# Later rests, earlier gelus and more unsplit tiles in the expert mixer of a two-layer trunk

## What was changed

The rest of a split tile whose ring place held an unsplit one is made by VectorE at two tiles ahead of its use and not at four; all rests keep their order. ScalarE does a tile's gelu ahead of the next coefficient and round, not behind them. In the part at tile 208 the bodies go from DDND to DNDN: of its 32 tiles 16 are unsplit, where it was 8.

```diff
-    Phase(208, 8, "vvvv", "DDND", (1, 1, 1, 1), None, 0, 2, 3, (1, 1, 1, 1)),
+    Phase(208, 8, "vvvv", "DNDN", (1, 1, 1, 1), None, 0, 2, 3, (1, 1, 1, 1)),
...
+RESTS_AT, _at = {e: [] for e in range(N_START, SEQ_TILES)}, 0
+for _e in range(N_START + SPLIT, SEQ_TILES):
+    if KIND[_e] == "D":
+        _at = max(_at, _e - 2 if KIND[_e - RING] == "N" else _e - SPLIT)
+        RESTS_AT[_at].append(_e)
...
 act.wait_ge(tile_used, val(i, 4, E0 + e + 1 + SPLIT))
+if stage.what[k] == "u":
+    act.activation(buf4[:, stage.uq % 2, ...], bank[(6, 5)[n % 2]][:, 0:TL], ACT.Gelu)\
+       .then_inc(gelu_done, 1)
+    n += 1
 if k in own and not last:
     coef_hi(i + 1, k)
...
 if target is not None and target[k] != "N":
     round_tile(l, e + SPLIT, it=i)
-if stage.what[k] == "u":
-    act.activation(buf4[:, stage.uq % 2, ...], bank[(6, 5)[n % 2]][:, 0:TL], ACT.Gelu)\
-       .then_inc(gelu_done, 1)
-    n += 1
...
-if e + SPLIT < SEQ_TILES and KIND[e + SPLIT] == "D":
-    rest(e + SPLIT)
+for x in RESTS_AT[e]:
+    rest(x)
```

More of the change, by code:

```diff
@@ L999, in body @@
                             act.wait_ge(tile_used, val(i, 4, E0 + e + 1 + SPLIT))
+                            if stage.what[k] == "u":
+                                act.activation(buf4[:, stage.uq % 2, bass.ds(val(i, stage.n_u, stage.u0 + n), 1), :]
+                                               .rearrange("p o t -> p (o t)"), bank[(6, 5)[n % 2]][:, 0:TL], ACT.Gelu)\
+                                   .then_inc(gelu_done, 1)
+                                n += 1
                             if k in own and not last:
@@ L1006, in body @@
                                 round_tile(l, e + SPLIT, it=i)
-                            if stage.what[k] == "u":
-                                act.activation(buf4[:, stage.uq % 2, bass.ds(val(i, stage.n_u, stage.u0 + n), 1), :]
-                                               .rearrange("p o t -> p (o t)"), bank[(6, 5)[n % 2]][:, 0:TL], ACT.Gelu)\
-                                   .then_inc(gelu_done, 1)
-                                n += 1
                     if stage.vq is not None:
```

## The program it belongs to

```python
q = (xb @ wq).reshape(P, PEER_HEADS, 2, D_HALF)
s = jnp.einsum('phcd,ckd->phck', q, sk)
sv, si = lax.top_k(s, PEER_TOPK)
...  # the 16 best of 16 x 16 pairs give eidx and, by a softmax, gate
ue = eu[eidx]                     # 128 x 128 experts, one neuron each
ve = ev[eidx]
act = gelu(jnp.einsum('phkd,pd->phk', ue, xb))
return jnp.einsum('phk,phkd->pd', gate * act, ve)
```

## Where the time went without the edit

| | before |
|---|---|
| median time of 3 runs | 2879.59 us |
| the profiled execution: time, span | 2876.98 us, 2875.1 us |
| PE busy | 2562.9 us (89%) |
| DVE busy | 2201.5 us (77%) |
| ACT busy | 877.7 us (31%) |
| mean granted TensorE clock | 0.939 |
| DVE idle ahead of rests (L2025) | 169.8 us, 169.3 of it behind ScalarE's rounds |
| TensorE idle ahead of one-hot products (L1497) | 147.9 us, 147.0 of it behind VectorE's gates |

### One profiled run, no edit

One profiled execution on the slowest core, in us unless ns is written; L12 is line 12 of the kernel. 1 busy time (PEld: TensorE's weight loads), 2 busy tenths in 40 slices (PEclk: granted clock), 3 DMA queues, 4 the chain that ended last, 5 costly groups with the idle time before them and its releaser, 6 DMA issues.

```text
span 2875.1 us, 55108 instructions
## 1 busy us (share of the span) xinstructions
PE 2562.9 (89%) x21740; PEld 2016.4 (70%) x21740; DVE 2201.5 (77%) x4401; ACT 877.7 (31%) x1447; POOL 1121.0 (39%) x699
## 2 busy tenths in 40 slices
PE   7978988899977999998779898899959999997788
PEld 5936767599965777776557554799847777774565
DVE  1625262579986999998779794589968999997778
ACT  3322232235401333332223322444203333332233
POOL 3500000158932554553226100569624554552244
PEclk8967989899998999999989999999989999998999
DMA  6333311235575999998669314345658998996677
GB/s 254 125 133 110 120 61 61 70 125 172 183 246 194 360 359 327 364 351 295 212 195 377 134 66 157 107 140 177 229 178 313 360 362 326 356 359 213 207 272 278
DMA packets 177596, 641.96 MB, mean 223 GB/s; under 512 B 20512, under 2 KB 22560, under 8 KB 177184
## 3 DMA queue, kind: packets, MB, share of 16 engines
q1 hardware_dynamic: 103712, 371.41, 36.4%
q0 software_dynamic: 73728, 268.47, 25.9%
HBM read 637.96 MB, written 1.84 MB: 223 GB/s over the span
## 4 chain that ended last, share of the span: by engine, by line
PE 55%; DVE 32%; issue 4%; DMA 3%; ACT 3%; POOL 1%; SPq 1%; ACTq 0%; DVEq 0%
PE banks L1435 17%; PE banks L1505 11%; DVE rows L2044 8%; DVE split L2025 6%; PE banks L1118 5%; DVE picks L2051 4%; PE banks L1376 4%; PE banks L1514 4%; DVE hot_i L1996 4%; PE banks L1190 3%; DVE hot_g L2006 3%; DVE gated L2018 2%; DMA ring<-in_w_tiles 2%; DVE hot_j L2000 2%; ACT split L786 2%
## 5 line engine op out<-in xcount | busy, mean ns | idle before, releaser
L1435 PE MATMUL banks<-h_parts,split 128*128 128x256 f32 (+1 forms) x6144 | 824.8, 293 | 11.6 <-POOL h_parts L731 10.3
L1435 PEld LDWEIGHTS banks<-h_parts,split 128*128 128x128 f32 x6144 | 787.2, 192 | 15.8 <-issue 9.3
L714 POOL TENSOR_TENSOR split<-ring,split 128x1024 fp32r<-128x1024 f32 x128 | 342.6, 2696 | 704.9 <-ACT split L786 704.4
L786 ACT ACTIVATE split<-ring 128x1024 fp32r<-128x1024 f32 x416 | 437.2, 1052 | 437.5 <-PE banks L1435 339.3
L724 POOL DMA_INDIRECT rows<-in_e_v,row_at x256 | 352.7, 1378 | 482.8 <-DVE picks L2051 444.8
L1505 PE MATMUL banks<-split,coef_parts 128*128 128x512 f32 x1920 | 503.6, 416 | 22.2 <-DVE coef_parts L2035 22.2
L724 POOL DMA_INDIRECT rows<-in_u_rows,row_at x256 | 340.3, 1329 | 443.9 <-DVE dots L2044 411.9
L2025 DVE TENSOR_TENSOR split<-ring,split 128x1024 fp32r<-128x1024 f32 x288 | 354.0, 1229 | 169.8 <-ACT split L786 169.3
L1505 PEld LDWEIGHTS banks<-split,coef_parts 128*128 128x128 f32 x1920 | 375.9, 201 | 109.7 <-DVE coef_parts L2035 25.7
L1514 PE MATMUL banks<-ring,coef_whole 128*128 128x512 f32 x768 | 349.5, 598 | 0.1
L2051 DVE SCALAR_TENSOR_TENSOR picks<-rows,row_gate,picks 128x1024 f32<-128x1024 f32 x252 | 315.7, 1277 | 1.6 <-DMA rows<-in_e_v,row_at 1.6
(11 more groups left out here) (281 smaller groups left out, 2762.3 us busy)
## 6 DMA issues: line engine op xcount, KB each, us to landing
ring<-in_e_u SPq DMA_DIRECT2D x256, 512.0 KB, 5.2
ring<-in_e_v SPq DMA_DIRECT2D x256, 512.0 KB, 5.3
ring<-in_w_tiles SPq DMA_DIRECT2D x167, 512.0 KB, 3.8
arena<-in_w_tiles SPq DMA_DIRECT2D x9, 512.0 KB, 16.3
rows<-in_u_rows,row_at POOLq DMA_INDIRECT x256, 6.5
rows<-in_e_v,row_at POOLq DMA_INDIRECT x256, 6.5
smallm<-in_w_tiles SPq DMA_DIRECT2D x4, 512.0 KB, 9.1
x_sb<-in_x_t SPq DMA_DIRECT2D x2, 768.0 KB, 6.8
```

Source lines behind the costliest of these rows:

```text
L714: pool.tensor_tensor(split[:, (2 * p_ + 1) * D:(2 * p_ + 2) * D], ring[:, r * D:(r + 1) * D], split[:, 2 * p_ * D:(2 * p_ + 1) * D].bitcas ...
L786: act.activation(split[:, 2 * p_ * D:(2 * p_ + 1) * D], ring[:, r * D:(r + 1) * D], ACT.Copy)\
L1435: mm = pe.matmul(out, part(e, x, c * P, (c + 1) * P), hp4[:, y, c, t0:], start=(c == 0 and x == 0 and y == 0), stop=(c == DC - 1 and x == 1))
```

## Forecast, written ahead of the run

Different engines bind different stretches; the change acts where they wait for each other. First part's end 32 us + third part 20 us - its ends 12 us = 40 us, so 2840 us, range 2812 to 2863.

## Measured

New time over old: 0.989, so faster.

The changed kernel takes 2845.59 us (median of 4 runs, 2844.99 to 2845.91) where the kernel before took 2879.17 us (4 runs, 2870.89 to 2879.84): 33.6 us less, a ratio of 0.989 with a 95% interval of 0.9872 to 0.9908. The profiled spans are 2843.6 and 2875.1 us, 31.5 us apart.

The account below looks back on a forecast made before the run.

Parts of the forecast that it names:

- 32 us from the end of the first part: End of the first part: with later rests and earlier gelu, about 16 of 18.4 us per layer go, 32 us in all.
- 20 us from the third part: Third part: an unsplit tile in every pair makes each link the short one, 1.25 us in each of 16 bodies.
- 12 us against it at the third part's ends: Both ends of the third part: the pattern changes and rounds wait for late loads, 6 us per layer lost.
- the prediction expected little of it: Steady state of the second and split parts: engines and DMA near full, so gelu's new place is worth little; no size.
- What the prediction said of the dropped rests: Third part: removed rests are those of every second tile, so the chain, going round every two tiles, is not cut.
- The way that the prediction named to a slower kernel: Third part's links all long (20 us more), boundaries 16 us per layer, first part weak: about 2900 us; slower 0.04.
- only 16 us per layer: First part, in the way to a slower kernel: it gives back only 16 us per layer.

## Review

### Why the prediction was right in its time, and which of its steps were not

The forecast was 2840 us with 2812 to 2863; the kernel went from 2879.17 to 2845.59 us. The sum was 32 us from the end of the first part (tiles 64 to 79, all unsplit), 20 us from the third part (tiles 208 to 239) and 12 us against it at the third part's ends. What stood behind each:

**Main cause: VectorE no longer stops, in its program order, at a rest whose tile cannot be loaded yet, ahead of one-hots that TensorE needs.** The stretch from the first unsplit product to tile 80 went from 112.2 to 95.0 us in each layer, 34.5 us in all; the prediction had 32. The trace of the kernel before showed it as a chain: a ring place is free when TensorE has finished an unsplit tile, the load of its successor lands, ScalarE rounds it, VectorE, which has stood 8.66 us at that rest, goes on to the one-hots, and only then TensorE, which has stood 9.86 us, gets its product.

```profile
875.41 1.06 ACT L786 ACTIVATE split<-ring 128x1024 fp32r<-128x1024 f32 x1 [13.28 <-DMA ring<-in_e_u]
876.50 1.23 DVE L2025 TENSOR_TENSOR split<-ring,split 128x1024 fp32r<-128x1024 f32 x1 [8.66 <-ACT split L786]
```

In the changed kernel VectorE still stands at that rest, for 2.76 us, but the part's last one-hots are made by then. The sum counted TensorE's stands of 8.54 and 9.86 us alone, 16 us per layer of them to go; in layer 0 they went to 0.22 and 1.41 us, with a new one of 1.35 us behind them, 15.4 us in all, and the two unsplit products right behind the old stands went from 5.05 and 5.70 us to 3.70 each. With the later rests alone put into the kernel before it took 2853.67 us, 0.9913 of before, and the stretch 98.9 and 100.4 us: 25.2 of the 34.5 us.

**The prediction gave the gelu no share of its own, and it has one only behind the rests.** With the gelu ahead of the round alone the time was 1.0004 of before, and VectorE stood 8.54 us as ever. With the rests moved, the next wait came up, 4.27 us of TensorE for a bank whose gelu stood behind a round that waited for its load. With both, and the third part left as it was, the kernel took 2844.22 us and the stretch 94.7 and 94.4 us. So the gelu's place is worth the other 9.3 us of the 34.5, and nothing that shows by itself: it is the second of two waits for the same late loads. In the part at tile 80, where the prediction expected little of it, the stretch took 217.05 and 215.81 us, and before 216.95 and 216.85. By the Trainium skill, "TensorE: Matmul & The Clock Gate", section "Architectural detail: the array is 16× 32×32, not 1× 128×128", ScalarE and VectorE each work through their instructions strictly first in, first out; the traces agree, since with the rests moved alone the gelus start at 872.09 us, 0.96 us behind a round that had waited for its load until 871.13.

**The step that failed: that each link of the third part becomes the short one.** A link is the time from one stand of TensorE to the next. In the kernel before the prediction saw a long link where TensorE had stood 2.96 us and its split tile took 4.18 us, and a short one where an unsplit tile lay in between, TensorE had stood 2.27 us and its split tile took 3.0 us. It forecast that with an unsplit tile in every pair all links are short, 20 us. The gaps came out as forecast, 2.28 us but at the part's ends, and the tiles still took 4.3 or 3.0 us, mostly in turn: behind the part's first tile six split tiles of each layer took 4.18 to 4.29 us before, and six take 4.26 to 4.56 us after. The bodies took 161.0 and 160.6 us where they had taken 161.1 and 161.6. The long links are the clock's: in the changed kernel the granted clock is 0.50 as the slow tile starts and 1.00 in the fast one, behind gaps that are the same to 0.01 us. With eight further products put into each gap the clock stayed at 1.00, all links but the first took 9.6 us, the bodies were 16.8 us shorter, and the stretch from tile 144 to tile 240, which holds them, 19.75. So most of the 20 us were there to be had, by giving TensorE work in its gaps and not by shortening a stand from 2.96 to 2.28 us. The trace of the kernel before already held the sign: over the two split tiles that the prediction compared, the granted clock (third number from the end) was 0.69 and 1.00.

```profile
1423.19:1427.37 4.18, 4.18 (x25) 3.23 (x22) 3.81 (x8) 0.00 (x0) 1.15 (x1) 0.69 0.73 241
1434.00:1436.97 2.97, 2.97 (x24) 2.31 (x21) 2.37 (x6) 0.00 (x0) 1.15 (x1) 1.00 0.81 288
```

What the prediction said of the dropped rests, that they are not on the chain, agrees with the runs: without them VectorE has 22.8 us less to do, and the short links take 9.6 us as before.

**The cost of the third part's ends was too large in the sum but real.** It was put at 12 us; the stretches give 6.9. At the step to tile 240 TensorE stands 9.10 and 7.82 us where it stood 4.35, 8.2 us more, since a round waits for a load that cannot start before an unsplit tile is done and the coefficients stand behind that round; the way into the third part became 1.4 us shorter. With the third part put back to its old pattern the kernel took 2844.22 us against 2845.59, no difference that these runs can tell.

So misses met: 20 us of which 1.1 came, against 5.1 us less lost at the ends and 2.5 us more in the first part. That the time came within 6 us of the forecast is in part luck. The way that the prediction named to a slower kernel, about 2900 us, was no worse than the sum in one term: its "only 16 us per layer" from the first part is what the sum itself had. The stretches on which the change acts leave 34.5 + 1.1 - 6.9 = 28.7 us. The profiled spans differ by 31.5 us; the other 2.8 are the sum of small gains and losses where the engines do the same work, the largest of them the 5.05 us by which the first unsplit product of layer 0 came sooner. The kernel before itself spread over 2871 to 2884 us in 13 runs.

### What to carry to other kernels

An engine that works in program order is best kept from waiting for a late transfer ahead of work that others need: first put what can be done at once, then what has to wait, and expect the next engine in order to hold the same wait when the first one is freed. A link of a chain that is longer every other time, behind gaps that are alike, is to be read against the granted clock before a cause in the program is sought. Dropping work that is not on the chain of a stretch, as the 16 rests here, left the stretch's short links as they were, at 9.6 us.

### What the runs showed of the hardware that was not expected

TensorE's granted clock went to the lower of its two levels (0.50, 1.2 GHz) and back to the upper (1.00, 2.4 GHz) in most pairs of links of the third part: behind one gap of 2.29 us it was 0.50 and behind the next, of 2.28 us, 1.00. The kernel before showed the same in this part: 0.69 over a split tile of 4.18 us, 1.00 over one of 2.97. The engine was busy for 26.87 of 36 us in the part (from 1332 us of the changed kernel, at a mean clock of 0.95). When 1.9 us of products that nobody reads were put into each gap, the engine was busy for 33.78 of 36 us, the clock 1.00, and the kernel faster by 28.3 us, of which the traces put 19.75 into this part and the stretches next to it. The Trainium skill, "TensorE: Matmul & The Clock Gate", section "HAM oscillation — how this bites in real kernels", tells of a loop whose pauses take the clock down again in each turn. The runs agree that pauses take it down, since with the gaps filled it stayed up; they differ in that it fell in about every other turn and not in each.
